# Output bank copied in two halves, x reloads and first rows moved, in an encoder step with differential attention

## The edit

A block's two query tiles are copied out of PO one at a time. The first copy waits for a signal that TensorE gives after the first tile's last matmul, and gives its own signal `po_half`; TensorE waits for it before the first tile's matmuls of the next block, and for `po_out` before the second's. The reload of x tile 16, with the waits for all K/V stores and q/k transposes before it, moves from the last projection item (135) to the step after the cache block of the last head, and tile 13 is reloaded with it; tiles 14 and 15 stay where they were. One output buffer moves out of tile 13, and `tmj`, a scratch output, becomes BF16. In the start, ScalarE copies the transposed rows out before it takes the squares of the tile three further on, and the work on lambda comes a few items later.

```diff
+PAIRS = [sum(1 for b in L0["blocks"][:n] if b["j"] < 8) for n in range(73)]
...
-        TMJ = at("tmj", 57344 + 4224, [128, 2, 129], F32)
-        ON = [at("on%d" % i, (62624, 63136, 63648, 56832, 64768)[i], [128, 2, 128], BF16) for i in range(5)]
+        TMJ = at("tmj", 57344 + 4224, [128, 2, 129], BF16)
+        ON = [at("on%d" % i, (62624, 63136, 63648, 62112, 64768)[i], [128, 2, 128], BF16) for i in range(5)]
...
+        pv_half, po_half = sig("pv_half"), sig("po_half")
...
# SyncE
-                    if q == 14:
+                    if q == 16:
                         e.wait_ge(ext_done.sem, ext_done.at(2))
                         e.dma_start(out=e8_d, in_=e8[:]).then_inc(*e8_out.up())
-                    if q == 135:
-
-                        for i in range(11):
-                            e.wait_ge(kv_out[i].sem, kv_out[i].at(ALL_USES[i]))
-                            e.wait_ge(qk_in[i].sem, qk_in[i].at(ALL_USES[i]))
-                        e.wait_ge(v_done.sem, v_done.at(136))
-                        e.dma_start(out=h[:, 16, :], in_=x_d[SEQ:NTOK, :]).then_inc(*x_in[16].up())
                 for n in L0["done"][g - 2]:
                     turn_block(n)
                 if g == L0["cache_done"][7] + 1:
                     e.wait_ge(pv_done.sem, pv_done.at(L0["cache_done"][7] + 1))
                     e.dma_start(out=grow[:], in_=g_mlp_d[0].partition_broadcast(128)).then_inc(*grow_in.up())
+
+                    for i in range(11):
+                        e.wait_ge(kv_out[i].sem, kv_out[i].at(ALL_USES[i]))
+                        e.wait_ge(qk_in[i].sem, qk_in[i].at(ALL_USES[i]))
+                    e.wait_ge(v_done.sem, v_done.at(136))
+                    for t in (16, 13):
+                        e.dma_start(out=h[:, t, :], in_=x_d[t * 128:(t + 1) * 128, :]).then_inc(*x_in[t].up())
                 if g == L0["count"] + 2:
                     for i in range(5):
                         e.wait_ge(o_in[i].sem, o_in[i].at((71 - i) // 5 + 1))
-                    for t in (13, 14, 15):
+                    for t in (14, 15):
                         e.dma_start(out=h[:, t, :], in_=x_d[t * 128:(t + 1) * 128, :]).then_inc(*x_in[t].up())
...
# VectorE, block_sums
-                e.wait_ge(pv_done.sem, pv_done.at(b["at"] + 1))
+                if m == 2:
+                    e.wait_ge(pv_half.sem, pv_half.at(PAIRS[n] + 1))
+                else:
+                    e.wait_ge(pv_done.sem, pv_done.at(b["at"] + 1))
                 if n:
                     e.wait_ge(sums_out.sem, sums_out.at(n))
-                e.tensor_copy(OC[:, 0:m, :], PO[:, 0:m, 0:258]).then_inc(*po_out.up())
-                e.wait_ge(po_out.sem, po_out.at(n + 1))
+                e.tensor_copy(OC[:, 0, :], PO[:, 0, 0:258]).then_inc(*po_half.up())
+                if m == 2:
+                    e.wait_ge(pv_done.sem, pv_done.at(b["at"] + 1))
+                    e.tensor_copy(OC[:, 1, :], PO[:, 1, 0:258]).then_inc(*po_out.up())
+                e.wait_ge(po_half.sem, po_half.at(n + 1))
+                e.wait_ge(po_out.sem, po_out.at(PAIRS[n + 1]))
...
# VectorE, main loop
-                    if q == 12:
+                    if q == 14:
                         lambda_sums()
-                    if q == 15:
+                    if q == 16:
                         lambda_value()
...
# ScalarE, start
+                first_rows_out(t)
                 if t + 3 < NT:
                     first_squares(t + 3)
-                first_rows_out(t)
-                if t == 13:
+                if t == NT - 1:
...
# TensorE, values
                 if st["first"] and st["n"]:
-                    e.wait_ge(po_out.sem, po_out.at(st["n"]))
+                    e.wait_ge(po_half.sem, po_half.at(st["n"]))
...
                     for i in range(2):
+                        if i == 1 and st["first"] and PAIRS[st["n"]]:
+                            e.wait_ge(po_out.sem, po_out.at(PAIRS[st["n"]]))
                         for b in range(2):
...
+                                if st["final"] and i == 0 and b == 0 and a == 1:
+                                    ins.then_inc(*pv_half.up())
```

More of the change, by code:

```diff
@@ L1371, in up @@
                             if l == 0:
-                                e.wait_ge(po_out.sem, po_out.at(72))
+                                e.wait_ge(po_half.sem, po_half.at(72))
+                                e.wait_ge(po_out.sem, po_out.at(PAIRS[72]))
                             else:
```

## The computation

```
# layer 0 (differential attention), then its MLP
hn = rmsnorm(h, g_attn[0]);  q, k, v = split(hn @ w_a_qkv)
q, k = rope(q), rope(k)                     # 8 heads, two 64-wide halves each
p = softmax(q1 k1 / 8, mask) - lam * softmax(q2 k2 / 8, mask)
o = rmsnorm(p @ v, a_subln) * (1 - lam0)    # chunk-causal mask, or cache + new rows
h = h + o @ w_a_o
h = h + square(relu(rmsnorm(h) @ w_ff1)) @ w_ff2
# layer 1: shared k/v, band attention with relative bias, a second MLP, final rmsnorm
```

## Baseline

| | |
|---|---|
| time, median of 3 (range) | 2034.87 us (2029.3 to 2036.95) |
| the profiled execution's own time | 2033.53 us |
| its span, slowest core (all cores) | 2031.0 us (2012.3 to 2031.0) |
| busy PE / DVE / ACT / POOL | 92% / 41% / 38% / 33% |
| copy `oc<-po`, two tiles (x64), median | 689 ns |
| the same, one tile (x8), shortest | 416 ns |
| values of layer 0, PE L1314 | first at 77.3 us, last at 622.4 us |
| first matmul of the first MLP | 655.8 us |

### Profiler output for the unedited kernel

The page is one execution under the profiler, slowest core; times in us unless marked ns, Lnnn a source line. Parts: engine busy times, 40 slices in busy tenths (PEclk is TensorE's granted clock), DMA queues, the critical chain, the costliest instruction groups (busy, mean ns, idle before and its releaser), DMA issues.

```text
span 2031.0 us, 43134 instructions; the slowest of 8 cores (2012.3 to 2031.0 us)
## 1 busy us (share of the span) xinstructions
PE 1860.4 (92%) x14888; PEld 953.0 (47%) x14888; DVE 828.6 (41%) x1912; ACT 774.5 (38%) x1085; POOL 678.2 (33%) x1257
## 2 busy tenths in 40 slices
PE   4799998998597999999999998989789999999997
PEld 2455554555353444444444455445334444444443
DVE  4666775667365121111114435555464111211134
ACT  5456654565353211111133325666543111111232
POOL 5645554454122423332253011011024223233332
PEclk9899999999798999999999999999799999999999
DMA  9756665665726224315055464454543402122012
GB/s 235 131 95 115 117 112 113 120 114 91 147 48 126 59 42 67 58 21 104 1 90 83 83 113 78 78 101 88 146 97 64 83 1 52 32 42 42 1 73 104
DMA packets 215154, 171.00 MB, mean 84 GB/s; under 512 B 155584, under 2 KB 197728, under 8 KB 210272
## 3 DMA queue, kind: packets, MB, share of 16 engines
q0 software_dynamic: 12192, 82.19, 22.4%
q1 hardware_dynamic: 200304, 77.15, 18.4%
q10 hardware_dynamic: 2448, 8.91, 1.4%
HBM read 176.42 MB, written 38.30 MB: 106 GB/s over the span
## 4 chain that ended last, share of the span: by engine, by line
PE 73%; DMA 8%; issue 5%; SPq 5%; DVE 4%; POOL 3%; ACT 1%; DVEq 0%; ACTq 0%; POOLq 0%
PE ps L1398 23%; PE pf L1380 12%; PE po L1380 11%; DMA akv<-kv 4%; PE po L1314 4%; PE pf L1240 4%; PE pf L1447 3%; PE pf L1454 2%; PE pf L1443 2%; SPq L505 2%; PE ps L1277 2%; PE pf L1248 2%; PE ps L1491 2%; PE po L1525 2%; PE pf L1422 1%
## 5 line engine op out<-in xcount | busy, mean ns | idle before, releaser
L995 DVE TENSOR_TENSOR h<-ps,h 128x1024 f32<-128x1024 f32 x136 | 166.6, 1225 | 731.0 <-PE ps L1398 731.0
L1143 ACT ACTIVATE pt<-ps 128x1024 bf16<-128x1024 f32 (+2 forms) x312 | 299.6, 964 | 229.8 <-PE ps L1277 169.3
L1162 ACT ACTIVATE rl<-po 128x512 f32<-128x512 f32 (+1 forms) x160 | 84.8, 532 | 490.4 <-PE po L1380 484.3
L1240 PE MATMUL pf<-wqkv,A 128*128 128x384 bf16 x1088 | 231.9, 333 | 11.7 <-DVE kv L893 7.2
L744 POOL TENSOR_TENSOR h1a<-rl 128x512 bf16<-128x512 f32 (+1 forms) x160 | 147.8, 926 | 255.0 <-ACT rl L1162 253.3
L744 POOL TENSOR_TENSOR h1b<-rl 128x512 bf16<-128x512 f32 (+1 forms) x160 | 145.1, 911 | 254.8 <-ACT rl L1162 254.0
L1314 PE MATMUL po<-vx,pt 128*128 128x129 bf16 x2176 | 178.1, 225 | 34.3 <-DVE oc L903 33.7
L1209 ACT ACTIVATE pt<-ps 128x768 bf16<-128x768 f32 (+2 forms) x184 | 154.1, 866 | 99.1 <-DVE ps L1028 51.1
L1314 PEld LDWEIGHTS po<-vx,pt 128*128 128x128 bf16 x2176 | 128.4, 99 | 87.3 <-issue 82.2
L1162 ACT ACTIVATE rl<-pf 128x512 f32<-128x512 f32 (+1 forms) x160 | 85.3, 533 | 153.5 <-PE pf L1380 140.1
L1099 ACT ACTIVATE jk<-h 128x1024 bf16<-128x1024 f32 x68 | 71.8, 1056 | 159.5 <-DVE h L995 92.9
(11 more groups left out here) (141 smaller groups left out, 2516.6 us busy)
## 6 DMA issues: line engine op xcount, KB each, us to landing
akv<-kv SPq DMA_DIRECT2D x136, 128.0 KB, 3.2
y<-ys SPq DMA_DIRECT2D x17, 512.0 KB, 2.6
cv<-cavx POOLq DMA_DIRECT2D x8, 1040.0 KB, 16.2
ck<-cakt POOLq DMA_DIRECT2D x8, 1024.0 KB, 10.9
w1b<-w_ff POOLq DMA_DIRECT2D x4, 2048.0 KB, 13.4
w2b<-w_ff POOLq DMA_DIRECT2D x4, 2048.0 KB, 14.2
h<-x ACTq DMA_DIRECT2D x13, 512.0 KB, 15.0
wqkv<-w_a_qkv POOLq DMA_DIRECT2D x16, 384.0 KB, 8.0
```

Source lines behind the costliest of these rows:

```text
L995: e.tensor_tensor(h[:, t, :], PS[k % 2][:].rearrange("p a n -> p (a n)"), h[:, t, :], ALU.add).then_inc(*hadd_done[l].up())
L1143: e.activation(out=PT[g % 3][:, :, 0:n], in_=PS[g % 2][:, :, 0:n], func=AF.Exp, scale=0.125).then_inc(*exp_done.up())
L1162: e.activation(out=RL[fc % 2][:, 0:n], in_=ring4(k)[:, 0:n], func=AF.Relu).then_inc(*relu_done[l].up())
L1240: ins = e.matmul(PF[:, q % 2, 0:384], A[:, kc, t * 128:(t + 1) * 128], W[u % 2][:, kc, :], start=(kc == 0), stop=(kc == 7))
```

## Forecast, written ahead of the run

The prediction took TensorE to bound the kernel, working except for named waits in layer 0's attention. Its terms summed as 2034.9 - 4 - 5 - 2.5 - 5 = about 2018 us, range 2006 to 2028.

## Measured

Change in run time: -0.72%.

The changed kernel takes 2018.1 us (median of 7, 2015.3 to 2026.9); the kernel before takes 2034.1 us beside it (median of 7). The ratio is 0.9928, with a 95% interval of 0.9904 to 0.9951: 0.5% to 1.0% faster. The profiled execution took 2026.9 us, the longest of the seven, with a span of 2025.0 us on its slowest core and 2002.6 us on its fastest. Executions in which the cores of a die ran at a lower granted clock and took longer are left out of every number here.

The account below looks back on a forecast made before the run.

Parts of the forecast that it names:

- Tile 16, 4 us: Wait on a transposed output block (17.2 us) in layer 0's attention: transposes issued as blocks finish, TensorE resumes 4 us earlier.
- about 548: Estimated landing time, in us, of the awaited transposes, slow beside weight loads; TensorE would resume 4 us earlier, not 17.
- Tile 13, 5 us: End of layer 0's attention: x tile 13 is there early, TensorE awaits only the transpose, then tile 14's x; gain 5 us.
- Start, 2.5 us: Kernel start: first transposed rows no longer copied behind squares that waited for x; GpSimd's rotations then start 2.5 us earlier.
- start about 2.5 us earlier: Kernel start: GpSimd's rotations, which set the pace after the first transposed rows, begin about 2.5 us earlier.
- Halved copy, 5 us: Output bank's copy in layer 0's attention: about 0.3 us of matmuls overlapped in 27 waits, 8 us at most; net 5 us.
- the first half ends about 0.5 us earlier: Output bank's copy: first half ends about 0.5 us earlier, second hardly; two copies of 0.42 us replace one of 0.69.
- what the halves take back: Output bank's copy: 64 times 0.15 us more of VectorE and waits behind slow stores reduce 8 us at most to 5.
- The way to a slower kernel: Extra copy and mid-block signals cost VectorE and TensorE 0.3 us in each of 64 blocks: 2040 us; chance of slower 0.05.

## Review

### Why the prediction was right, and where its terms were not

Four terms were forecast: 4 us from the reload of x tile 16 moved away from the last projection item, 5 us from tile 13 being there early, 2.5 us from the new order at the start, and 5 us from the halved copy, 2018 us in all. 2018.1 us were measured. The sum was right; two of its terms were not.

**The main cause is the reloads.** With them moved alone the kernel took 2023.2 us, ratio 0.9942 (0.9919 to 0.9965), and the mean over the cores' spans (below: mean span) fell by 10.9 us, of the 14.4 us that it falls with the whole change. The forecast for both reload terms was 9 us. The two were not moved apart; their shares are read from where the trace gets shorter.

- *Tile 16, 4 us: right.* SyncE used to wait for the last K/V stores, one of which took 21.9 us, before it issued the transposes of finished blocks; TensorE waited 16.7 us (mean over cores) for the first of them. Without that wait the transposes are issued as blocks are finished, but the awaited one takes 19.2 us to land, and TensorE still waits 13.4 us: 3.3 us less. Store and transposes alike landed only with a load of GpSimd, that of w1a, the first MLP weight. Every transfer that SyncE issued while this load was in flight landed 0.2 to 1.9 us after it (8 cores of both traces). The first output projection began 6.6 us after the load had landed in the kernel before, and 1.8 us after it in the changed one. So the move saved the way from the landed store to the landed transposes, not the wait for the load, as forecast (transposes at "about 548", for a load that landed at 546.2 us). Those 4.8 us show as 3.1 us, since the load itself landed 1.6 us later behind the last q/k/v projection. That the weight load beside them, not the transposes themselves, fills the rest was argued in the prediction and then shown: with the load of w1a issued five projection items later the transpose took 7.4 us, the wait 0.3 us, and the mean span fell by another 9.8 us. The Trainium skill, "DMA: Bandwidth & Descriptors", section "Issuing engines are not separate DMA queues", says that transfers started by different engines run on the same 16 DMA engines and interleave; by that rule a GpSimd load slows a SyncE transpose, and the trace agrees (19.2 us beside the w1a load, 7.4 us with it moved).
- *Tile 13, 5 us: right.* From the last values matmul to the last output projection the time fell by 5.8 us, by 5.2 us with the reloads alone. TensorE's 10 us wait for the residual add became one of 3.6 us for the last transpose, and the next stop was x tile 14, as forecast.
- *Start, 2.5 us: mis-sized.* The first transposed rows were copied 5.0 us earlier, but TensorE then waits about 3 us for the first q/k/v weights, which the prediction put at nothing, so the first values matmul came 2.0 us earlier. The step "start about 2.5 us earlier" was then carried to the end of the kernel. With the start alone changed, 1.8 us at the first values matmul were 0.5 us at the last output projection, and the mean span of the one execution timed was 2023.3 us against 2023.5; with the start alone put back in the changed kernel the mean span rose by 1.4 us. Where the gain is lost on the way stays open.
- *Halved copy, 5 us: mis-sized.* With the halves alone the ratio was 1.000 (0.9983 to 1.0017), so they are worth at most 3.5 us either way; with them taken out of the changed kernel the mean span rose by 1.2 us, within the scatter. Two steps failed. The first is "the first half ends about 0.5 us earlier": in every wait of TensorE for this copy VectorE came to it straight from other work, at the median 1.6 us after the block's last values matmul had started, so the earlier signal started no such copy earlier, and only the shorter copy (421 ns for 689) remained. Four kernels with the copy in one piece and four with the halves compare as follows, in us from 77 to 505 us, averaged over their traces: the wait for the copy fell from 29.0 to 23.9, about 0.2 in each of some 23 cases. The second is what the halves take back. TensorE stopped a second time for the second half (eight matmuls behind a wait took 0.72 us for 0.63), and the values matmuls' busy time rose from 148.6 to 151.8; the short waits for VectorE's K/V copy rose from 3.5 to 4.3. These two take back about 4 of the 5.1. From the first values matmul to the last q/k/v projection 432.7 us passed for 435.0 (each of the four below each of the others), so the halves do save 2.3 us there, 1.3 more than these rows explain. From the first output projection to the last values matmul they lose again: 70.3 to 71.0 us without them, 71.5 to 71.9 with them. What exactly costs that 1.1 us was not isolated; with w1a's load later it was 69.5 us with the halves, so the loads beside that stretch matter too.

How 9 + 7.5 forecast us gave the measured 16: the reloads brought 10.9 us of mean span, the other two parts 3.5 us together, which is 14.4; the median of the slowest core fell by 16.0 us, and its interval (0.49% to 0.96%, 10 to 20 us) holds both. The two small parts so brought 4 us less than forecast. Reloads that brought 1.9 us more, and a slowest core that fell by 1.6 us more than the mean of the cores, made up for most of it. That 2018 was met to 0.1 us is luck to that extent: about 4 us of the agreement are errors that cancelled.

The way to a slower kernel that the prediction named (0.3 us in each of 64 blocks, and slow transfers absorbing the rest) did not occur: over all of layer 0 the values matmuls' busy time rose by 2.3 us, 0.04 us for each block (178.7 to 181.0 us, four traces of each kind), and the extra copy cost VectorE 0.15 us as forecast (421 and 416 ns for 689).

### What to carry to other kernels

A wait in an engine's program delays everything queued behind it: look for waits that guard something not needed soon (here a reload used 67 us later) standing ahead of transfers that another engine needs now. Removing such a wait gives only what the next limit leaves, here 3.3 of 16.7 us, since a weight load was in flight and the awaited transfers landed with it; the rest was had by moving the load, so the two should be tried together. Splitting a handover in two so that it can start earlier pays only if the engine that takes it over is free by then: look at what that engine does just before. And count the second stop of the engine that waits before counting the overlap.

### What the runs showed of the hardware

- A small transfer beside a large load takes much longer than alone, and lands with the load: one block's transpose landed in 19.2 us beside the load of w1a (first MLP weight), in 7.4 us without it, with the rest of the output projection's weights still loading, and in 2.3 us with no load in flight (issued at 551.9 us of the changed kernel). In the seven traces in which that load is at its old place, every transfer that SyncE issued while it was in flight landed 0.2 to 2.3 us after it. The last block's transpose takes 12.4 to 14.2 us, with a weight load (w2a) issued a microsecond before it, and lands 0.2 to 0.4 us after that load.
- Copying [128 x 516] f32 out of PSUM took 689 ns on VectorE, [128 x 258] 421 ns; half the elements cost 61% of the time.
- The signal in the middle of a block's last matmuls cost nothing that the timeline shows: from the start of its six values matmuls to the next projection matmul 0.36 us pass with it and without it (median of 304 cases on the eight cores of each trace, 200 to 500 us).
